# Five first x tiles loaded at once, SyncE's queue in a new order, FFN loads issued by SyncE, weight casts by column quarters

### Which function is being tuned?

```python
h = rmsnorm(x, norm1_g)
q, k, v, g, bg, cg, xt = split(h @ w_in)          # 7 blocks of 512 columns
q, k = rotary(q, pos), rotary(k, pos) * RET_HD ** -0.5
o, R_new = retention_chunkwise(q, k, v, state)    # 4 heads of 128, chunks of 128
o_ret = silu(g) * groupnorm(o)
o_conv = bg * conv3(cg * xt)
x = x + concat(o_ret, o_conv) @ w_out
h2 = rmsnorm(x, norm2_g)
x = x + (silu(h2 @ w_gate) * (h2 @ w_up)) @ w_down   # D_FF = 2816
y = rmsnorm(x, norm_f_g)
```

### What does the change do?

The first five x tiles are asked for at the start, into xin0, xin1, xr0, xr1 and Rf0, and the first four tables with them; GpSimd asks for the first block of w_in before them in its order and for the other blocks and w_out at new stages K. Vblk gets stages J of its own, ahead of the S stages that use it. SyncE's queue is split into what goes out at a stage (at_once), 4 stages later (soon) and 10 stages later (later). The loads of the cast FFN weights move from ScalarE's queue to SyncE's, and the store of h2 from SyncE's to ScalarE's. The casts of w_gate and w_up go by quarters of 704 columns, in place of quarters of 256 rows. In the first group the convolution's blocks go C for all four, then x and B in turn. ScalarE runs one small Silu at the start.

```diff
-LEAD = 12
+SOON = 4
+LATER = 10
+GUQ = 704
...
-FIRST = ("X0*2 Y0 P0 X0 Y0 P0 X0 Y0 P0 X4 Y0 P0 Y4 P4 Z4 "
-         "Q0*4 Q4 Q0*4 Q4 R0.00 Q0 X1 Q0 R0.01 Q0 Y1 Q0 R0.02 Q4 P1 G0 R0.10 G0 R0.03 G0 X1 R0.11 G0 Y1 R0.04 G4 R0.12 P1 "
-         "C0 R0.20 C0*2 X1 C0 R0.13 R0.21 C4 Y1 R0.14 C0 R0.22 P1 C0*2 R0.30 C0 X1 C4 R0.23 R0.31 C0 Y1 R0.24 C0 R0.32 "
-         "C0 P1 C0 C4 R0.33 ")
-MIDDLE = ("Qn Xm {0} Qn {1} Ym Qn {0} Gn Pm Gn Rn.00 Gn*2 Rn.01 Qn Xm Qn Rn.02 Ym Qn S4 Bo W0 Bo Pm Rn.03 Bo No Rn.10 Bo Rn.04 Mo "
-          "Qn No Rn.11 Qn Mo Ho Qn Rn.12 Xm S4 Bo Ho W0 Bo Ym Bo Rn.13 Rn.20 No Bo Pm Mo Qn Rn.14 No Qn Rn.21 Mo W0 "
-          "Qn Ho Cn Rn.22 Xm Cn Ho S4 Cn Rn.30 Ym Cn Rn.23 Cn Rn.31 Cn Rn.24 W0 Cn Rn.32 Cn Pm Cn Rn.33 Cn S4 Cn Rn.34 Cn ")
+FIRST = ("K0 X0*2 Y0 K0 X0 P0 Y0 X0 K0 P0 Y0 X4 P0 Y0 K0*6 P0 Y4 Q0*3 P4 Q0 Q4 Q0*4 Q4 R0.00 Q0 X1 Q0 R0.01 Q0 Y1 Q0 R0.02 Q4 P1 "
+         "G0 R0.10 G0 Z4 G0 X1 R0.03 G0 Y1 R0.11 G4 R0.04 P1 C0 R0.12 C0*2 X1 C0 R0.20 C4 Y1 R0.13 "
+         "R0.21 C0*2 R0.22 P1 C0 R0.14 C0 R0.30 X1 C0*2 R0.31 R0.23 C0 Y1 C0 R0.32 C4 R0.24 C4 P1 R0.33 ")
+MIDDLE = ("Qn Xm {0} Qn {1} Ym Qn {0} Gn Pm Gn Rn.00 Gn*2 Rn.01 J4 Qn Xm Qn Rn.02 Ym Qn S4 Bo W0 Bo Pm J4 Rn.03 Bo No Rn.10 Bo "
+          "Rn.04 Mo Qn No Rn.11 Qn Mo Ho Qn Rn.12 Xm S4 Bo Ho W0 Bo Ym Bo Rn.13 Rn.20 No Bo J4 Pm Mo Qn Rn.14 No Qn Rn.21 Mo W0 "
+          "Qn Ho Cn Rn.22 Xm Cn Ho S4 Cn Rn.30 Ym Cn Rn.23 Cn J4 Rn.31 Cn Rn.24 W0 Cn Rn.32 Cn Pm Cn Rn.33 Cn S4 Cn Rn.34 Cn ")
...
-    return (k % 4, k // 4) if g == 0 else (k // 3, k % 3)
+    if g == 0:
+        return (k, 0) if k < 4 else ((k - 4) // 2, 1 + k % 2)
+    return k // 3, k % 3
...
+        def x_buf(i):
+
+            if 2 <= i < 5:
+                return (xr[0][:, :], xr[1][:, :], Rf[0][:, :, :].rearrange("p b v -> p (b v)"))[i - 2], x_first[i - 2], 16
+            n = i if i < 2 else i - 3
+            return xin[n % 2][:, :], xin_in[n % 2], 16 * (n // 2 + 1)
 
...
-            def load_gu(j):
-                if j == 0:
-                    act.wait_ge(gate_cast, 64)
-                    act.wait_ge(up_cast, 64)
-                    filled(act, ("g", 3, 3))
-                elif j < 4:
-                    filled(act, ("q", 15, BV))
-                elif j == 4:
-                    filled(act, last_conv(3))
-                elif j == 8:
-                    act.wait_ge(qk_done, len(RO))
-                elif j == 9:
-                    filled(act, ("o", 15, 1))
-                for tt, src in enumerate((gate_s, up_s)):
-                    act.dma_start(out=gu[j][:, :, tt, :], in_=src[:, j * 256:(j + 1) * 256].rearrange("(kc p) n -> p kc n", p=128)
-                                  ).then_inc(gu_in[j], 16)
+            act.wait_ge(pool_own, 1)
+            act.activation(out=junk[:, 0:4], in_=mhalf[:, :], func=AF.Silu).then_inc(warm, 1)
+            prior.append((warm, 1))
 
...
-                elif stage == "L":
-                    load_gu(k)
+                    turned_out(act, ("h", t))
+                    act.dma_start(out=h2_s[t], in_=h2st[:, :, :].rearrange("p kc n -> p (kc n)")).then_inc(h2_out, 16)
...
-            for blk in LOAD_ORDER[:4]:
-                load_w_in(blk)
...
-                elif stage == "Z":
-                    for blk in LOAD_ORDER[4:]:
-                        load_w_in(blk)
-                    for half in range(2):
-                        pool.dma_start(out=w_out[half][:, :, :],
-                                       in_=w_out_d[:, half * 512:(half + 1) * 512].rearrange("(kc p) n -> p kc n", p=128)
-                                       ).then_inc(w_out_in, 16)
+                elif stage == "K" and k < 7:
+                    load_w_in(LOAD_ORDER[k])
+                elif stage == "K":
+                    half = k - 7
+                    pool.dma_start(out=w_out[half][:, :, :],
+                                   in_=w_out_d[:, half * 512:(half + 1) * 512].rearrange("(kc p) n -> p kc n", p=128)
...
-                elif stage == "S" and 2 <= k < 10:
-                    it = k - 2
+                elif stage == "J":
+                    it = k
...
-                    src, dst, cast = ((w_gate_d, gate_s, gate_cast), (w_up_d, up_s, up_cast))[k // 4]
-                    rows = slice(256 * (k % 4), 256 * (k % 4) + 256)
-                    pool.dma_start(out=dst[rows, :], in_=src[rows, :]).then_inc(cast, 16)
+                    src, dst, cast = ((w_gate_d, gate_s, gate_cast), (w_up_d, up_s, up_cast))[k % 2]
+                    part = slice(GUQ * (k // 2), GUQ * (k // 2) + GUQ)
+                    pool.dma_start(out=dst[:, part], in_=src[:, part]).then_inc(cast[k // 2], 16)
...
         def sync_program(sp):
-            def load(stage, g, k):
+            def load_gu(j):
+                if j == 0:
+                    filled(sp, ("g", 3, 3))
+                elif j < 4:
+                    filled(sp, ("q", 15, BV))
+                elif j == 4:
+                    filled(sp, last_conv(3))
+                    drained(sp, last_conv(3))
+                elif j == 8:
+                    sp.wait_ge(qk_done, len(RO))
+                elif j == 9:
+                    filled(sp, ("o", 15, 1))
+                for tt, (src, cast) in enumerate(((gate_s, gate_cast), (up_s, up_cast))):
+                    for part in {j * 256 // GUQ, (j * 256 + 255) // GUQ}:
+                        sp.wait_ge(cast[part], 16)
+                    sp.dma_start(out=gu[j][:, :, tt, :], in_=src[:, j * 256:(j + 1) * 256].rearrange("(kc p) n -> p kc n", p=128)
+                                 ).then_inc(gu_in[j], 16)
+
+            def load_x(i):
+                dst, arrived, _ = x_buf(i)
+                t = BY_X[i]
+                sp.dma_start(out=dst, in_=x_d[t * 128:(t + 1) * 128, :]).then_inc(arrived, 16)
+
+            def load_xr(n):
+                t = BY_N[n]
+                sp.dma_start(out=xr[n % 2][:, :], in_=x_d[t * 128:(t + 1) * 128, :]).then_inc(xr_in[n % 2], 16)
+
+            def load_tab(i):
+                t, blk = BY_ROT[i]
+                sp.dma_start(out=tab[i % 4][:, :], in_=tabs_d[t, int(blk == BK)]).then_inc(tab_in[i % 4], 16)
+
+            def load_state(it):
+                h, b0 = it // 2, (it % 2) * HB
+                sp.dma_start(out=Rf[it % 2][:, :, :], in_=sr_d[b0:b0 + HB, h, :, :].rearrange("b d v -> d b v")
+                             ).then_inc(rf_in[it % 2], 16)
+
+            def at_once(stage, g, k):
+
                 T = MIX[g] if stage not in "FDEU" else FFN[g]
-                if stage == "X" and XO[T[k]] >= 2:
+                if stage == "Y":
                     i = XO[T[k]]
-                    sp.wait_ge(hb0_done, i - 1)
-                    load_x(i)
+                    sp.wait_ge(hb0_done, i + 1)
+                    if i < 2 or 5 <= i < NT - 2:
+                        load_x(i + 5 if i < 2 else i + 2)
+                    elif i < 4:
+                        load_xr(i - 2)
+                    elif i == 4:
+                        sp.dma_start(out=g2b[:, :], in_=g2b_d).then_inc(g2_in, 16)
+                        load_state(1)
+                        load_state(0)
                 elif stage == "Q":
                     blk, s = qstep(g, k)
-                    if blk != BV:
-                        i = RO[T[s], blk]
-                        if i >= 4:
-                            drained(sp, ("q",) + BY_ROT[i - 4])
-                        sp.dma_start(out=tab[i % 4][:, :], in_=tabs_d[T[s], int(blk == BK)]).then_inc(tab_in[i % 4], 16)
-                elif stage == "S" and 2 <= k < 10:
-                    it = k - 2
-                    h, b0 = it // 2, (it % 2) * HB
-                    if it >= 2:
-                        sp.wait_ge(rf_out[it % 2], 16 * (it // 2))
-                    sp.dma_start(out=Rf[it % 2][:, :, :], in_=sr_d[b0:b0 + HB, h, :, :].rearrange("b d v -> d b v")
-                                 ).then_inc(rf_in[it % 2], 16)
-                elif stage == "B" and k % 2 == 0:
-                    t = T[k // 2]
-                    n = NO[t]
-                    if n >= 2:
-                        sp.wait_ge(x2_out[n % 2], 16 * (n // 2))
-                        sp.wait_ge(hb3_done, n - 1)
-                    sp.dma_start(out=xr[n % 2][:, :], in_=x_d[t * 128:(t + 1) * 128, :]).then_inc(xr_in[n % 2], 16)
-                elif stage == "F" and k == 0:
-                    if g == 0:
-                        filled(sp, ("o", SMP, 1))
-                        sp.wait_ge(rf_out[0], 64)
-                        sp.wait_ge(rf_out[1], 64)
-                        sp.wait_ge(cvs_out, 16)
-                        sp.dma_start(out=gfb[:, :], in_=gfb_d).then_inc(gf_in, 16)
-                    else:
-                        filled(sp, ("f", g - 1, NFC - 1, 1))
+                    if blk != BV and RO[T[s], blk] + 4 < len(RO):
+                        drained(sp, ("q", T[s], blk))
+                        load_tab(RO[T[s], blk] + 4)
+                elif stage == "L":
```

(128 more changed lines are left out.)

### What does the profiler show before the change?

One profiled execution on the slowest core, in us unless ns is written; L12 is line 12 of the kernel. 1 busy time (PEld: TensorE's weight loads), 2 busy tenths in 40 slices (PEclk: granted clock), 3 DMA queues, 4 the chain that ended last, 5 costly groups with the idle time before them and its releaser, 6 DMA issues.

```text
span 997.2 us, 13977 instructions; the slowest of 8 cores (973.2 to 997.2 us)
## 1 busy us (share of the span) xinstructions
PE 858.0 (86%) x4740; PEld 445.9 (45%) x4740; DVE 348.7 (35%) x665; ACT 232.0 (23%) x411; POOL 162.2 (16%) x270
## 2 busy tenths in 40 slices
PE   0599696668978799879738999999999999999996
PEld 0345353434434455434313444444456546645653
DVE  1244753345543585644302112211132132223212
ACT  2135243323233324321203102111021111111110
POOL 2351132341332422411010001000000000000000
PEclk9999798688987799989878999999999999999999
DMA  9998217787478971576699311301030012013001
GB/s 191 192 220 179 59 48 124 171 182 170 136 182 173 169 205 51 198 210 170 181 178 222 104 43 43 127 1 32 22 126 1 33 43 85 1 40 120 1 1 64
DMA packets 79016, 112.14 MB, mean 112 GB/s; under 512 B 3746, under 2 KB 58402, under 8 KB 78436
## 3 DMA queue, kind: packets, MB, share of 16 engines
q1 hardware_dynamic: 37956, 64.06, 19.9%
q0 software_dynamic: 15664, 26.74, 19.4%
q10 hardware_dynamic: 25328, 20.45, 7.2%
HBM read 111.17 MB, written 38.34 MB: 150 GB/s over the span
## 4 chain that ended last, share of the span: by engine, by line
PE 64%; DMA 13%; DVE 7%; ACTq 5%; issue 4%; POOL 4%; ACT 2%; SPq 1%; DVEq 0%; POOLq 0%
PE pb L413 44%; PE pb L574 16%; DMA tab<-tabs 6%; ACTq L604 4%; DMA xin<-x 3%; DMA Rf<-sret 2%; PE pT L430 2%; POOL Vblk L991 1%; DMA h_s<-h2st 1%; ACTq L688 1%; DVE hb L895 1%; POOL rstd L937 1%; DVE hb L765 1%; DVE Ccp L750 1%; POOL grstd L948 1%
## 5 line engine op out<-in xcount | busy, mean ns | idle before, releaser
L413 PE MATMUL pb<-h2T,gu 128*128 128x384 bf16 (+1 forms) x1760 | 327.3, 348 | 18.9 <-ACT sgg L704 18.9
L413 PEld LDWEIGHTS pb<-h2T,gu 128*128 128x128 bf16 x1760 | 172.5, 98 | 172.0 <-issue 22.3
L574 PE MATMUL pb<-wdn,aT 128*128 128x512 bf16 x748 | 162.3, 379 | 0.0
L901 DVE TENSOR_TENSOR aT<-pb,sgg 128x384 bf16<-128x384 f32 (+1 forms) x110 | 67.2, 611 | 264.9 <-PE pb L413 223.9
L413 PE MATMUL pb<-h1T,w_in 128*128 128x512 bf16 x512 | 127.8, 400 | 0.0
L704 ACT ACTIVATE sgg<-pb 128x384 bf16<-128x384 f32 (+1 forms) x110 | 58.6, 533 | 285.7 <-PE pb L413 246.3
L935 POOL TENSOR_SCALAR ms<-ss 128x1 f32<-128x1 f32 x51 | 12.0, 235 | 621.1 <-ACT junk L587 619.8
L574 PEld LDWEIGHTS pb<-wdn,aT 128*128 128x128 bf16 x748 | 73.3, 98 | 87.8
L413 PE MATMUL pb<-w_in,h1T 128*128 128x512 bf16 x384 | 91.8, 390 | 0.0
L413 PEld LDWEIGHTS pb<-h1T,w_in 128*128 128x128 bf16 x512 | 50.6, 102 | 56.6 <-issue 11.4
L413 PE MATMUL pb<-w_out,oT 128*128 128x512 bf16 x256 | 68.0, 420 | 6.1 <-ACT sgg L704 6.1
(11 more groups left out here) (94 smaller groups left out, 635.5 us busy)
## 6 DMA issues: line engine op xcount, KB each, us to landing
xin<-x SPq DMA_DIRECT2D x17, 512.0 KB, 9.0
tab<-tabs SPq DMA_DIRECT2D x34, 256.0 KB, 7.3
xr<-x SPq DMA_DIRECT2D x17, 512.0 KB, 5.8
x_s<-xr ACTq DMA_DIRECT2D x17, 512.0 KB, 7.3
xr<-x_s SPq DMA_DIRECT2D x17, 512.0 KB, 5.6
y<-xr SPq DMA_DIRECT2D x17, 512.0 KB, 2.6
w_in<-w_in POOLq DMA_DIRECT2D x7, 1024.0 KB, 34.6
gate_s<-w_gate POOLq DMA_DIRECT2D x4, 1408.0 KB, 18.6
```

Source lines behind the costliest of these rows:

```text
L413: ins = pe.matmul(bk[:, 0:N], lhsT=lhsT, rhs=rhs, start=(i == 0), stop=(i == len(chunks) - 1))
L574: ins = pe.matmul(bk[:, :], lhsT=aT[:, fc, s * 128:(s + 1) * 128], rhs=wdn[:, fc, half * 512:(half + 1) * 512], start=(fc == 0), stop=(fc ...
L901: dve.tensor_tensor(out=aT[:, fc, 0:N], in0=bk[:, 0:N], in1=sgg[fc % 2][:, 0:N], op=ALU.mult).then_inc(free_sem(("f", g, fc, 1)), 1)
```

### How long did it take before?

| What | Before |
|---|---|
| time, median of 3 runs | 1010.38 us (1007.74 to 1017.45) |
| profiled execution, its own time | 998.81 us |
| span of its slowest core (core 5) | 997.2 us |
| spans of all 8 cores | 973.2 to 997.2 us |
| mean granted TensorE clock on that core | 0.940 |
| TensorE busy (matmuls) | 858.0 us, 86% |
| VectorE, ScalarE, GpSimd busy | 348.7, 232.0, 162.2 us |
| moved by DMA | 112.14 MB |
| chain that ended last | PE 64%, DMA 13%, DVE 7%, ACTq 5%, issue 4%, POOL 4% |

### What did the forecast say?

The prediction took TensorE's gaps in the mixing part, where its inputs arrive late, as the whole question; gains of 57 us less 12 us given back leave 45 us, from 1010.4 to 965 us, range 938 to 996 us.

### Did it help?

Change in run time: -4.0%.

The changed kernel takes 967.61 us (median of 4 runs, 960.49 to 970.42), against 1009.06 us for the kernel before in the same comparison (1001.48 to 1017.45). The ratio is 0.9603, with a 95% interval of 0.9517 to 0.9688: 3.97% of 1009.06, or 40 us, is gone. Medians here are of all runs; the ratios leave disturbed executions out, so where the two differ the ratio is used.

A forecast was written before the change was run, and what follows sets the result against it.

The forecast's parts named there:

- ScalarE freed at the handover to the FFN: FFN loads issued by SyncE free ScalarE: 18 of TensorE's 25.0 us waiting for activations; h2 copies no longer behind issues, 5 us.
- Vblk, the tile that GpSimd builds for the sampled states, earlier: Mixing part: building Vblk earlier in GpSimd's order takes away 12 of the 20.1 us that TensorE waited for it.
- States and tables earlier: Mixing part: state loads ahead of other waits take 6 of 16.3 us; rotary tables no longer behind a state store, 8 us.
- Five x tiles at once: Five x tiles asked for ahead of all but the first projection weights replace transfers like one of 10.14 us; 8 us.
- 12 us given back to full DMA engines and smaller pieces: Mixing part: earlier loads take bandwidth from others on nearly full DMA engines, and casts move in smaller pieces; 12 us lost.
- The forecast's other side: SyncE's queue with 22 FFN loads holds back a table or h2 tile several times: about 1025 us; slower by over 1%, 0.05.

### Why was the prediction right?

The main cause of the 40 us is the swap of two queues: SyncE issues the FFN weight loads, and ScalarE stores h2. With only the FFN loads put back on ScalarE the changed kernel took 999.91 us (0.9927 of the kernel before, in place of 0.9603), so putting them back gives up 33 of the 40 us. With only the h2 store put back on SyncE it took 1024.8 us (1.0107), and with both put back 1023.22 us (1.0120): the new order of SyncE's queue gains nothing unless the h2 store is out of it. The forecast was 965 us with a range of 938 to 996, the time 967.61 us.

Term by term:

- *ScalarE freed at the handover to the FFN, 18 us for its sgg activations (the SiLU of the FFN's gate), and 5 us for its h2 copies.* The mechanism was right and the size too small. From the first gate of the fourth group to the end of the first FFN block the kernel before took 200.6 us, the changed one 172.2, and the changed one with the FFN loads back on ScalarE 201.8: 29.6 us in the profiled executions, 33 us in the time, for 23 forecast. Before, the sgg activations stood 39.4 us behind the issue of DMAs, and TensorE waited 25.0 us for them on the slowest core (14.2 us on the median core); after, both waits are gone. The forecast counted waits alone: in this stretch TensorE's waits fell from 28.8 to 7.7 us, and the other 7 us are the same work done in less time, at a mean clock of 0.99 in place of 0.93 (means of the eight cores).
- *Vblk, the tile that GpSimd builds for the sampled states, earlier, 12 us.* In the profiled executions that is its size, though not by the way forecast, so the match is luck: with Vblk at its old place the middle took 224.9 us, 212.6 us with the change. TensorE's wait for Vblk went whole (30.3 us with Vblk at its old place), not 12 of 20.1 us, and other waits took its place, so that all its waits together stayed the same (on the slowest cores 110.8 us with Vblk at its old place, 112.3 with the change); what fell is TensorE's busy time (852.3 and 844.3 us), at a higher clock. In the time the 12 us could not be told from none (ratio 0.9604 with an interval of 0.9474 to 0.9733).
- *States and tables earlier, 6 and 8 us.* The middle gained 22.7 us in all; without Vblk's 12.3 some 10 us are left for these 14, not split further.
- *Five x tiles at once, 8 us.* This step failed, in sign. The fourth tile was normalised at 20.8 us in place of 28.0 (median of the cores), so 7 us were gained, and then the start as a whole lost 16.6 us. The cause is a line of the diff that the forecast read as a gain: two state loads right behind the fifth x tile. SyncE spent 17.65 us issuing them, the fifth rotary table came behind them, and TensorE waited 24.0 us. With these loads moved behind the first group's tables, the start took 136.0 us in place of 151.4 (134.8 before the change). So even without that loss nothing of the 8 us was left at the end of the start.
- *12 us given back to full DMA engines and smaller pieces.* Such a term was right to have, but what took the time back was the place of two loads in one queue, at a moment when the DMA engines were full (a share of 1.09 and 1.10 from 25 to 75 us), and in the middle a new wait of TensorE for normalised tiles, 26.0 us where there had been 1.9, behind a residual tile that took 24.45 us to land. The casts by columns were not tried alone.

Gains and loss together were 34.5 us on the median core and 40 us in the time, for 45 forecast. That the total came so near is in part luck: the start came out 24.6 us worse than its term, and the 12 us held back and 5.4 us more at the handover covered most of that.

The forecast's other side was a wait in SyncE's queue that holds back an h2 tile several times, at 1025 us. It is real: with the h2 store on SyncE the kernel took 1024.8 us (about 1020 by its ratio of 1.0107), and ScalarE waited 130.6 us for its stores. The store was held twice: it was asked for late, behind transfers with waits of their own, and once asked for it landed only after those ahead of it in SyncE's queue (20.61 and 23.94 us from asking to landing in two cases; 8.27 us from ScalarE's queue in the changed kernel, ahead of two SyncE loads asked for before it). The forecast gave the move of that store no term; it is what keeps the change from ending there. The moves alone in the kernel before took 989.99 us, 19 us less than before, and not the 33 us of the changed kernel: there a residual x tile stood right behind the ten FFN loads in SyncE's old order, and TensorE waited 10.9 us in one piece for the sum with it, a wait that neither the kernel before nor the changed one has. The handover was then 184.2 us, 172.2 us in the changed kernel.

The Trainium skill (DMA: Bandwidth & Descriptors, section "Issuing engines are not separate DMA queues") says that transfers started by different engines run on the same 16 DMA engines, and that using several saves only the sequencer's time to start them, usually small beside the DMA. The runs are in keeping with the first, as the ten loads took 16 us of issue on either engine, but no view here tells which DMA engine carried what. They differ from the second in two ways: putting these issues back on ScalarE cost 33 us of the kernel, because ScalarE had work to do that TensorE waited for; and the choice of engine changed more than the time to start, because a store from ScalarE's queue landed ahead of transfers that SyncE had asked for earlier. Here the measurement decides.

### What carries over to other kernels?

Ask of each engine that issues DMAs what stands behind the issue in its program: where TensorE waits for that engine's results, move the issue to one without arithmetic, and look for the line "issue" among the waits of ScalarE. Then go through the queue that takes them over: a short store that frees a buffer must not stand behind transfers that wait for other things, nor behind large ones asked for just before it. Before the time of a wait is counted as a gain, look for the wait that will take its place. A load that is asked for early is not free when the DMA engines are full; put first what the next instruction needs.

### What did the runs show of the hardware?

The time to issue a DMA was not a constant. A state load took SyncE 0.38 us at 175.22 us in the run with the h2 store on SyncE, and two of them together 17.65 us near the start of the changed kernel, with the DMA share at 1.09. The share alone does not set it: with the two loads moved behind the tables both took 3.23 us, at a share of 1.08. A FFN load on ScalarE took 0.37 us at the least and 10.14 us at the most in the kernel before. While ScalarE issued, its arithmetic was held: 39.4 us ahead of two activations. What sets the time to issue is not shown.

The transfers of SyncE's queue landed in the order in which they were asked for: all 157 whose landing the trace of the changed kernel's slowest core tells, and all but 2 of 1256 over its eight cores, those by at most 0.6 us. Between two queues it was not so: a store that ScalarE asked for at 192.60 us landed at 203.74 us, ahead of five transfers that SyncE had asked for from 177.72 to 190.64 us and that landed from 204.57 to 214.59 us.

Where TensorE stood idle its granted clock was lower: from 50 to 75 us of the changed kernel, around the wait of 24.0 us, TensorE was busy 9.85 us at a granted clock of 0.62, between its two levels of 1.2 and 2.4 GHz; with the state loads moved, 24.97 us at 0.93. The same 4740 matmuls took 858.0 us of TensorE before and 844.3 us after.
